# Mixer projections from high and low parts, with moved splits, decays and norm steps

### Which function is being tuned?

```python
h = x + 0.5 * rmsnorm(swiglu(rmsnorm(x, n_f1_pre), w_f1_gate, w_f1_up, w_f1_down), n_f1_post)
u = rmsnorm(h, n_mix_pre)
q, k, v, iq, ik, iw, hq, hf, hi, hgate = jnp.split(u @ w_in, cuts, axis=-1)
...
att = dsa_attention(q, k_all, v_all, iq, ik_all, iw, q_pos)
o_hg, s_fin = hgrn2(hq, hf, hi, lb, s0)
o_hg = rmsnorm(o_hg, hg_norm) * jax.nn.silu(hgate)
h = h + rmsnorm(concatenate([att, o_hg]) @ w_out, n_mix_post)
h = h + 0.5 * rmsnorm(swiglu(rmsnorm(h, n_f2_pre), w_f2_gate, w_f2_up, w_f2_down), n_f2_post)
gate = jax.nn.sigmoid(rmsnorm(h, n_ple_pre) @ w_ple_gate)
h = h + rmsnorm((p_emb @ w_ple_proj) * gate, n_ple_post)
```

### What does the change do?

The weights of `iq` and `kvi` are split like the others, and both are multiplied from parts. ScalarE writes the high part of u chunk by chunk and VectorE the low part between the chunks of x, instead of each in one piece afterwards. The first two weight tiles of the second layer get slots of their own, loaded after the second feed-forward block, and are split ahead of the embedding gate's steps. A Silu on one column is run after the copy of `ikT`. In the mixer the decay of the sample states is taken out of `keep_head` and put further down. The mean square of the recurrence's heads is made as columns and its root on 12 columns, not on rows of 320. Twelve small matmuls on constants are put in front of the last mean of a layer.

```diff
@@ def _ring():
         ring(2, ffn(1))
+        if L:
+            for n in range(2):
+                loads[n - len(ffn(1))] = ((L, "gateup1", n), 5 + n)
@@ sync: load
-                if earlier is not None:
+                if SLOT_OF[name] in (5, 6):
+                    wait_of(sp, tile_done, name[0] - 1, "down2", 2 * KT - 1)
+                elif earlier is not None:
                     wait_of(sp, tile_done, *earlier)
@@ is_split
-            return name is not None and name[1] in ("gateup1", "down1", "hf", "hq", "out", "gateup2", "down2", "ple")
+            return name is not None and name[1] in ("gateup1", "down1", "iq", "kvi", "hf", "hq", "out", "gateup2", "down2", "ple")
@@ scalar
+                    if stage == 1:
+                        act.activation(u2_hi[:, j, :], src, ACT.Copy, scale=gains[:, norm, L, j:j + 1]
+                                       ).then_inc(*named(u2_hi_ready, L, j))
...
-                wait_of(act, u_ready, L, 1, KT - 1)
-                act.activation(u2_hi[:, :, :], u[:, :, :], ACT.Copy).then_inc(*named(u2_hi_ready, L))
+                for i in range(2):
+                    split_hi((L, "kvi", i))
                 root_of(L, "x", 1)
...
                 auxa(L, "ikT", ikT[:, :], lambda b: b[:, 0:T])
+                act.activation(warm[:, :], eps[:, :], ACT.Silu).then_inc(*once(warmed))
...
                     act.activation(scaled[1][:, h, :], bank, ACT.Square).then_inc(*once(auxa_read))
+
+                def decay_states(h):
                     for b in range(SEQS):
                         ins = act.activation(state[:, b, h, :], state[:, b, h, :], ACT.Copy,
                                              scale=ends[:, h, 1 + b:2 + b])
...
                 keep_head(0)
+                decay_states(0)
                 keep_head(1)
                 for k in range(2):
                     for g in range(2):
                         auxa(L, f"pT1_{k}{g}", probsT[1][:, k, 4 * g:4 * g + 4, :],
                              lambda b: b.rearrange("p (h t) -> p h t", h=4))
+                decay_states(1)
...
+                warm_root()
                 split_hi((L, "out", 0))
                 keep_head(2)
...
+                decay_states(2)
                 keep_head(3)
-                act.wait_ge(inv_o_ready.sem, inv_o_ready.at(L, 1))
-                act.activation(inv_o[:, :], inv_o[:, :], ACT.Sqrt).then_inc(*once(r_o_ready))
+                act.wait_ge(auxd_done.sem, auxd_done.at(L, AUXD["ms_o"] + 1))
+                for t, (_, m) in enumerate(TOK_TILES):
+                    ins = act.activation(root_o[0:m, t, :], ps[0:m, (2, 7)[AUXD["ms_o"] % 2], HG * t:HG * t + HG],
+                                         ACT.Sqrt, bias=eps[0:m, 0:1])
+                ins.then_inc(*once(root_o_ready))
+                decay_states(3)
...
+                split_hi(ahead((L, "ple", 3), 1))
+                split_hi(ahead((L, "ple", 3), 2))
                 root_of(L, "x", 3)
...
-                    if j in (4, 6):
-                        split_hi(ahead((L, "ple", 3), j // 2 - 1))
@@ vector
+            def low_of_u(L, j):
+                wait_of(dve, u2_hi_ready, L, j)
+                dve.tensor_tensor(u2_lo[:, j, :], u[:, j, :], u2_hi[:, j, :].bitcast(F32), ALU.subtract
+                                  ).then_inc(*named(u2_lo_ready, L, j))
...
+                    if stage == 0 and j:
+                        low_of_u(L, j - 1)
...
-                dve.tensor_tensor(u2_lo[:, :, :], u[:, :, :], u2_hi[:, :, :].bitcast(F32), ALU.subtract
-                                  ).then_inc(*named(u2_lo_ready, L))
+                for i in range(2):
+                    split_lo((L, "kvi", i))
+
                 column_of(L, "x", 1)
...
                 split_lo((L, "ple", 3))
+                split_lo(ahead((L, "ple", 3), 1))
                 column_of(L, "x", 3)
+                split_lo(ahead((L, "ple", 3), 2))
...
-                    if j == 5:
-                        split_lo(ahead((L, "ple", 3), 1))
                 ple_y_of(KT - 1)
-                split_lo(ahead((L, "ple", 3), 2))
@@ tensor
-                    product(bank[0:m, 0:328], lambda c: u[:, c, a:a + m], s, named(tile_done, L, "kvi", 1, t))
+                    product_split(bank[0:m, 0:328], lambda c: u2_hi[:, c, a:a + m], lambda c: u2_lo[:, c, a:a + m],
+                                  hi, lo, named(tile_done, L, "kvi", 1, t))
...
                 for c in range(KT):
-                    wait_of(pe, u_ready, L, 1, c)
+                    wait_of(pe, u2_hi_ready, L, c)
                     for kind, i, k in tiles:
-                        s = slots[SLOT_OF[L, kind, i]][:, :].rearrange("p (k n) -> p k n", k=KT)
-                        ins = pe.matmul(ps[:, MIX_BANK[2 * i + k], 0:T], s[:, c, 128 * k:128 * k + 128], u[:, c, :],
-                                        start=(c == 0), stop=(c == KT - 1))
+                        for part in iq_parts[i]:
+                            pe.matmul(ps[:, MIX_BANK[2 * i + k], 0:T], part[:, c, 128 * k:128 * k + 128], u2_hi[:, c, :],
+                                      start=(c == 0 and part is iq_parts[i][0]), stop=False)
+                    wait_of(pe, u2_lo_ready, L, c)
+                    for kind, i, k in tiles:
+                        ins = pe.matmul(ps[:, MIX_BANK[2 * i + k], 0:T], iq_parts[i][0][:, c, 128 * k:128 * k + 128],
+                                        u2_lo[:, c, :], start=False, stop=(c == KT - 1))
...
-                    ins = pe.matmul(bank[32 * h:32 * h + 32, 0:T], mean_head[:, 0:32], scaled[1][:, h, :],
-                                    start=True, stop=True)
+                    for t, (a, m) in enumerate(TOK_TILES):
+                        ins = pe.matmul(bank[0:m, HG * t + h:HG * t + h + 1], scaled[1][:, h, a:a + m],
+                                        mean_head[:, 0:1], start=(h == 0 and t == 0), stop=(h == HG - 1 and t == 2),
+                                        skip_group_check=True)
...
-                    pe.matmul(bank[:, 0:T], mean_head[32 * h:32 * h + 1, :], inv_o[32 * h:32 * h + 1, :],
-                              start=True, stop=True).then_inc(*once(auxd_done))
+                    for t, (a, m) in enumerate(TOK_TILES):
+                        ins = pe.matmul(bank[:, a:a + m], r_o[0:m, t, h:h + 1].to_broadcast([m, P]),
+                                        identity[0:m, 0:m], start=True, stop=True, skip_group_check=True)
+                    ins.then_inc(*once(auxd_done))
...
+                wait_of(pe, gate_scaled, L, "ple", 2)
+                keep_going(2, 12)
                 mean(L, "y", 3, 0)
```

More of the change, by code:

```diff
@@ L53, in _ring @@
         ring(2, ffn(1))
+        if L:
+            for n in range(2):
+                loads[n - len(ffn(1))] = ((L, "gateup1", n), 5 + n)
         ring(0, [(L, kind, i) for kind in ("iq", "kvi") for i in range(2)])
-        loads.extend(((L, kind, i), i + (5 if kind == "hq" else 0))
+        loads.extend(((L, kind, i), i + (7 if kind == "hq" else 0))
                      for kind in ("hf", "hq", "q", "hi", "hgate") for i in range(2))
@@ L83, in size_of @@
 def size_of(name):
-    return HALF_FT * P if name[1].startswith("down") else WORDS
+    return HALF_FT * P if name[1].startswith("down") else KT // 2 * 328 if name[1] == "kvi" else WORDS
 def requests_of(kind):
@@ L351, in build @@
         root, r_col = place("root", [P, 3]), place("r_col", [P, 3])
-        inv_o = place("inv_o", [P, T], at=cursor[0])
+        root_o = place("root_o", [P, 3, HG], at=cursor[0])
+        r_o = place("r_o", [P, 3, HG], at=cursor[0] + 64)
         sq = place("sq", [P, 4 * T + P - TS])
@@ L380, in build @@
         slots += [place(f"slot{i}", [P, WORDS], at=blocks_at + 4 * WORDS * b) for i, b in ((2, 1), (3, 2), (4, 3))]
-        slot_hi = [place(f"slot{i}_hi", [P, WORDS], F32R, at=blocks_at + 4 * WORDS * b)
-                   for i, b in enumerate((4, 5, 0, 3))]
-        slots += [place(f"slot{5 + i}", [P, WORDS], at=blocks_at + 4 * WORDS * (4 + i)) for i in range(2)]
+        beside = shared + 4 * KT * T
+        slots += [place(f"slot{5 + i}", [P, WORDS], at=beside + 4 * WORDS * i) for i in range(2)]
+        slot_hi = {i: place(f"slot{i}_hi", [P, WORDS], F32R, at=blocks_at + 4 * WORDS * b)
+                   for i, b in enumerate((4, 5, 0, 3))}
+        for i in range(2):
+            slot_hi[5 + i] = place(f"slot{5 + i}_hi", [P, WORDS], F32R, at=beside + 4 * WORDS * (2 + i))
+        slots += [place(f"slot{7 + i}", [P, WORDS], at=blocks_at + 4 * WORDS * (4 + i)) for i in range(2)]
         slot_lo = [place(f"slot{i}_lo", [P, WORDS], F32R, at=at) for i, at in enumerate(
             (slots_at, slots_at + 4 * WORDS, blocks_at + 4 * WORDS, blocks_at + 8 * WORDS, blocks_at + 12 * WORDS,
-             blocks_at + 16 * WORDS, blocks_at + 20 * WORDS))]
+             beside, beside + 4 * WORDS, blocks_at + 16 * WORDS, blocks_at + 20 * WORDS))]
```

(44 more changed lines are left out.)

### What did one profiled run look like?

How to read it: one execution, slowest core, us unless ns; L and a number is a source line. 1 busy time by engine, 2 the same in 40 slices (tenths; PEclk the granted TensorE clock), 3 DMA queues, 4 the chain that set the end, 5 groups by cost and what they waited for, 6 DMA issues and landing times.

```text
span 1603.3 us, 24401 instructions
## 1 busy us (share of the span) xinstructions
PE 1551.2 (97%) x10092; PEld 1437.7 (90%) x10092; DVE 902.9 (56%) x1317; ACT 626.7 (39%) x904; POOL 490.6 (31%) x387
## 2 busy tenths in 40 slices
PE   6999999999999999999899999999999999999997
PEld 6999998778659999999899999978776799999996
DVE  4765433568754765543676553245886457564445
ACT  4433333332454533234653333333424454333363
POOL 2554301412102554400345541013321035453011
PEclk9999999999989999999999999999999799999998
DMA  8555455642145455455435544655311446555530
GB/s 234 138 155 140 125 155 128 177 112 63 53 104 137 135 146 144 126 176 172 106 98 142 156 133 142 163 150 139 90 53 34 131 106 172 144 158 146 151 124 34
DMA packets 375794, 208.03 MB, mean 130 GB/s; under 512 B 50426, under 2 KB 372900, under 8 KB 375556
## 3 DMA queue, kind: packets, MB, share of 16 engines
q1 hardware_dynamic: 373732, 199.13, 45.7%
q0 software_dynamic: 1664, 5.54, 1.1%
q10 hardware_dynamic: 288, 1.81, 0.3%
HBM read 199.60 MB, written 6.85 MB: 129 GB/s over the span
## 4 chain that ended last, share of the span: by engine, by line
PE 89%; ACT 5%; DVE 4%; issue 1%; DMA 0%; POOL 0%; SPq 0%; POOLq 0%; DVEq 0%; ACTq 0%
PE ps L1720 19%; PE ps L1721 19%; PE ps L1722 18%; PE ps L1711 4%; PE ps L1838 4%; PE ps L2010 2%; PE ps L1923 2%; PE ps L1686 1%; PE ps L1834 1%; PE ps L1835 1%; PE ps L1836 1%; PE ps L2218 1%; PE ps L2220 1%; PE ps L2222 1%; PE ps L2190 1%
## 5 line engine op out<-in xcount | busy, mean ns | idle before, releaser
L1168 DVE TENSOR_TENSOR slot_lo<-slot,slot_hi 128x2048 fp32r<-128x2048 f32 (+1 forms) x160 | 324.4, 2031 | 204.4 <-ACT slot_hi L859 204.3
L859 ACT ACTIVATE slot_hi<-slot 128x2048 fp32r<-128x2048 f32 (+1 forms) x160 | 272.7, 1705 | 398.6 <-DMA slot<-in_w_f_up 277.5
L1720 PE MATMUL ps<-u_hi,slot_hi 128*128 128x320 f32 x1344 | 419.3, 312 | 0.5 <-DVE slot_lo L1168 0.4
L1721 PE MATMUL ps<-u_lo,slot_hi 128*128 128x320 f32 x1344 | 414.2, 308 | 0.0
L1722 PE MATMUL ps<-u_hi,slot_lo 128*128 128x320 f32 x1344 | 413.4, 308 | 0.0
L725 POOL TENSOR_TENSOR hidden_tmp<-gate_out,up_out 128x320 f32<-128x320 f32 x88 | 225.2, 2559 | 266.7 <-ACT gate_out L924 266.4
L1720 PEld LDWEIGHTS ps<-u_hi,slot_hi 128*128 128x128 f32 x1344 | 252.1, 188 | 1.2 <-issue 1.2
L1722 PEld LDWEIGHTS ps<-u_hi,slot_lo 128*128 128x128 f32 x1344 | 252.4, 188 | 0.0
L1721 PEld LDWEIGHTS ps<-u_lo,slot_hi 128*128 128x128 f32 x1344 | 251.9, 187 | 0.0
L1721 PE MATMUL ps<-hidden_lo,slot_hi 128*128 128x320 f32 x704 | 217.8, 309 | 0.0
L1722 PE MATMUL ps<-hidden_hi,slot_lo 128*128 128x320 f32 x704 | 217.8, 309 | 0.0
(11 more groups left out here) (312 smaller groups left out, 2338.3 us busy)
## 6 DMA issues: line engine op xcount, KB each, us to landing
slot<-in_w_f_gate SPq DMA_DIRECT2D x88, 512.0 KB, 4.0
slot<-in_w_f_up SPq DMA_DIRECT2D x88, 512.0 KB, 5.3
slot<-in_w_f_down SPq DMA_DIRECT2D x64, 704.0 KB, 4.6
slot<-in_w_in SPq DMA_DIRECT2D x16, 1024.0 KB, 5.4
slot<-in_w_in SPq DMA_DIRECT2D x32, 256.0 KB, 4.4
slot<-in_w_ple_gate SPq DMA_DIRECT2D x8, 1024.0 KB, 5.2
state<-in_state_hgrn SPq DMA_DIRECT2D x8, 512.0 KB, 5.9
slot<-in_w_out SPq DMA_DIRECT2D x16, 256.0 KB, 4.1
```

What stands on the lines that cost most here:

```text
L859: act.activation(hi_of(name), slots[SLOT_OF[name]][:, 0:size_of(name)], ACT.Copy).then_inc(*named(hi_ready, *name))
L1168: dve.tensor_tensor(lo_of(name), slots[SLOT_OF[name]][:, 0:size_of(name)], hi_of(name).bitcast(F32), ALU.subtract).then_inc(*named(lo_read ...
L1720: pe.matmul(bank, hi(k), rhs_hi[k], start=(k == 0), stop=False)
L1721: pe.matmul(bank, hi(k), rhs_lo[k], start=False, stop=False)
```

### How long did it take before?

| what | value |
|---|---|
| median of 3 runs | 1609.2 us (1609.12 to 1611.67) |
| the profiled execution, its time / its span | 1605.35 us / 1603.3 us |
| PE busy | 1551.2 us (97%) |
| PEld, DVE, ACT, POOL busy | 90%, 56%, 39%, 31% |
| chain that ended last | PE 89%, ACT 5%, DVE 4%, issue 1% |
| granted TensorE clock, mean | 0.98 |

### What was expected?

In the mixer TensorE works nearly without a break, handing over at a few places to a DMA, ScalarE and VectorE chain. Gains of 12 us (both layers), 4.3 and 2.5 make 19, with head-norm clock 21: 1588 us, range 1574 to 1598.

### Did it help?

The edit saved 1.1% of the run time.

The changed kernel takes 1592.2 us (median of four runs, 1590.6 to 1594.9) beside 1610.4 us of the kernel before on the same chip: 18.2 us less, a ratio of 0.9888 with a 95% interval of 0.9869 to 0.9907. Of the two medians, the one of before lies 5.1 us above the profiled execution's time (1605.35 us), the one of the changed kernel 1.1 us (1591.11 us), so 4 of the 18.2 us are in no trace.

The account below looks back on a forecast made before the run.

Parts of the forecast that it names:

- The head norm: Norm of the recurrence's heads in the mixer: about 1.5 us a layer gained, as its 1.28 us table load goes.
- Parts: Mixer front: TensorE saves about 3.4 us a layer at indexer queries, 2.5 at keys; 0 to 1 us kept.
- The Silu table: Mixer: moving the Silu table load takes 1.3 us a layer off.
- The decay: Mixer: moving the states' decay from ahead of the probabilities' copies gains about 2.1 us a layer, 0.7 at the samples' probabilities.
- a little for the clock: Head norm: a small clock gain that takes the sum from 19 to 21 us.
- The layer boundary: Between layers: two splits of the next weights leave the chain, 4.3 us; filler keeps the clock up, about 2.5 over both ends.
- The slow side that the prediction named: Mixer front: delayed pages and gate weights idle TensorE, its clock falls, 12 us a layer more, 1613 us; slower 0.06.

### Why was the prediction right or wrong?

**The forecast came out near, 18.2 us measured for 21, but in part by luck.** The gain has two main causes: decays of the states that no longer stand ahead of the copies of the probabilities (11.2 us over both layers in the traces), and a layer boundary without the splits and without a fall of TensorE's clock (6.8 us). Each came back when undone: with the second head's decay put back in each layer the span was 10.2 us longer, 8.5 us of it in that stage; with the splits put back the boundary was 7.7 us longer. The head norm worked against them: with its row form alone put back, the kernel took 1581.5 us, a span 9.6 us shorter. Against the forecast the decays gave 5.6 us more and the head norm, forecast at 3 us and 2 more for the clock, cost 9.4 us, so the two errors cancelled only in part: the traces show 14.0 us for the 21. That the medians differ by 18.2 us has to do with the profiled execution of before, which at 1605.35 us was faster than each of the four runs of the result (1609.1 to 1612.2); where those lose their time no trace shows.

**Parts: right in the main.** The prediction said that TensorE would save about 5.9 us a layer on queries and keys, and that 0 to 1 us would be kept, because the last x, the page loads behind it and the forget-gate weights behind those come later. TensorE reached the key pages 5.5 us earlier in the first layer, then waited 4.1 us in one piece, and the forget gate started 1.5 and 0.2 us earlier after the queries' start than before. The last x came 2.2 us later, not the 3 us forecast. With the low parts of u taken out from between the chunks of x, the split of those weights came 1.92 us earlier and the stage was 1.65 and 3.5 us shorter, so that chain binds it, although that kernel as a whole stayed at 1591.5 us. With the front put back as it was, the stage was 1.7 us longer over both layers, but the queries started 0.8 us earlier, also over both, as TensorE doesn't wait for a second copy of u: about 0.9 us are left of the parts. In the traces a float32 product of 320 columns stood 0.546 us and a matmul on parts 0.15 us, 3.7 times less. The Trainium skill, "FP8 and Floating Point Precision", section TensorE Precision Notes, says that true float32 takes 4 passes through the array; the trace comes near that, if a matmul on parts is counted as one pass.

**The Silu table: right.** 1.3 us a layer were forecast, 1.42 us measured in both. The load of 1.28 us moved from between the indexer's scores to a stretch in which ScalarE was idle, and TensorE's wait for ScalarE there fell from 2.13 to 0.71 us, by the same 1.42; this is read from the two traces, and it was not undone alone. The Trainium skill, "ScalarE activation tables: per-element evaluation and per-set limits", section What a function is on this engine, gives 1283 ns for a load; the trace agrees, with 1.28 us.

**The decay: right in its mechanism, off in its size.** The terms were 2.1 us a layer at the prompt's probabilities and 0.7 us at the samples'; measured were 5.05 and 0.55 us (together the 5.60 of the stage). The forecast took the wait and left out what it does to TensorE's clock. In the kernel before, TensorE waited 2.1 us there in either layer, and the windows behind the wait were granted 0.84, 0.50 and 0.81 in the first layer and 0.80, 0.50 and 0.80 in the second; in the changed kernel the clock stays at 1.00. With the second head's decay put back TensorE waited 2.1 us in either layer; in the first the next windows were granted 0.59 and 0.50 and the stage lost 6.6 us, in the second the clock stayed at 1.00 and it lost 2.0 us.

**The head norm: wrong.** The step that failed is "about 1.5 us at the head norm, whose table load of 1.28 us goes", with "a little for the clock" on top. It counted the shorter chain of root and reciprocal and left out that the column form is more work for TensorE: the spread became 24 records instead of 8 and took 7.1 us where the row form takes 4.0, the mean square 2.95 instead of 1.6 us. The spread ran near half clock in both forms (granted 0.50 and 0.55) and the first layer's mean square at 1.00 in both, so it is the form that differs. The stage lost 4.5 and 5.0 us. The gain from the table load wasn't there either: with the row form kept and the load moved away, the spread began 5.05 us after the mean square, as it had before, since TensorE then waited 1.50 us for VectorE's additions to the states in place of the root. The stage as a whole took 8.98 and 8.36 us beside 9.26. That the fourth decay still holds the bank was right: in the changed kernel too TensorE waited 1.05 us for those additions.

**The layer boundary: right in its sum.** 4.3 us were forecast for the splits, of which the two rows named (1.82 and 2.29 us) give 4.1, and 2.5 us for the clock over both ends; measured were 6.8 us between the layers and 0.5 us at the end. Without the filler alone the boundary was 2.7 us longer, at a granted clock of 0.68 and then 0.50. How the 6.8 us divide between splits and clock is not shown: with the splits put back and the filler kept, the filler ran out, TensorE waited 4.1 us and the clock fell to 0.50 as well.

**The slow side that the prediction named, 1613 us through an idle TensorE in the front of the mixer, was half there:** TensorE did idle and the clock did fall (0.58 granted from 299 to 302 us), but what ran then was mostly transposes behind ScalarE's copies, and the stage lost nothing.

### What carries over to other kernels?

Shortening the products of a stage moves its end only as far as the transfers behind its inputs allow: follow the last input to the next stage's weights before counting matmul time. A wait on TensorE can cost two or three times its length when the clock falls behind it (here 2.1 us cost 5.05 and 6.6 us), and twelve matmuls on constants held the clock at 1.00 here. A smaller reciprocal or root is no gain if the new layout gives TensorE more matmuls for the same result (24 records beside 8 for the spread of the head norm's root): count its records on both sides. And a step that stands on the chain may hide another that ends almost as late: with the table load of 1.28 us moved away and the row form kept, TensorE waited 1.50 us in the head norm as before, for another engine.

### What did the runs show that was not expected?

With the second head's decay put back, the same wait of 2.1 us, in the same code, cost 6.6 us in one layer and 2.0 us in the other of one execution, as the clock fell or held. And the stage from the samples' values to the recurrence's half of the output products, the same in all kernels here, took between 10.2 and 13.9 us, as the clock came back sooner or later: before, it was 10.17 us in the first layer, where the windows were granted 1.00 again from 482 us on, and 13.94 in the second, where they stayed at 0.50 until 1276 us. Differences of 2 or 3 us between two kernels are in this kernel not to be read from one span, but from the stage that was changed.
